# Earlier loads and rounding of the third FFN pair's weights in layers 0 to 2

### What is the reference?

```python
def ada_mod(cond, w, b):
    mod = jax.nn.silu(cond) @ w + b
    return tuple(m[:, None, :] for m in jnp.split(mod, N_MOD, axis=-1))

def conv_ffn(h, w_in, w_conv, b_conv, w_out):
    u = dwconv3(h @ w_in, w_conv, b_conv)      # depthwise width-3 conv over positions
    gate, val = jnp.split(u, 2, axis=-1)
    return (jax.nn.silu(gate) * val) @ w_out

# in every layer i:
xs = xs + g2s * conv_ffn(modulate(xs, sh2s, sc2s), w_ffn_in[i], w_ffn_conv[i], b_ffn_conv[i], w_ffn_out[i])
```

### What does the change do?

For layers 0 to 2 SyncE issues, after the second pair's weights, the third pair's weights (slots 0, 1) and only then the second and third pairs' modulation units (slots 2, 3). ScalarE rounds the third pair's weights within the first pair, each after the conv of the tile that used the buffer; before, it did so within the second pair. GpSimd's cuts follow the rounding. The order on VectorE, GpSimd and TensorE is as it was.

```diff
@@ SyncE
-            with sp.Fori(1, n_units // SLOTS) as i:
-                for s in range(SLOTS):
-
-                    sp.wait_ge(unit_done[s], i)
-                    sp.dma_start(raw[s][:], a["stream"][ds(i * SLOTS + s, 1)].rearrange("o p n -> (o p) n")
-                                 ).then_inc(raw_ready[s], 16)
+
+            def load(s, i):
+                sp.wait_ge(unit_done[s], i)
+                sp.dma_start(raw[s][:], a["stream"][ds(i * SLOTS + s, 1)].rearrange("o p n -> (o p) n")
+                             ).then_inc(raw_ready[s], 16)
+
+            def in_order(first, last):
+                with sp.Fori(first, last) as i:
+                    for s in range(SLOTS):
+                        load(s, i)
+
+            done = 1
+            for layer in range(DEPTH):
+                if ada_in_ffn(layer):
+                    start = ffn_start(layer) // SLOTS
+                    in_order(done, start + 1)
+                    for slots in ((0, 1), (2, 3)):
+                        for i in (start + 1, start + 2):
+                            for s in slots:
+                                load(s, i)
+                    done = start + 3
+            in_order(done, n_units // SLOTS)
@@ ScalarE, ffn
-                    def pair(i, z, gate, banks, ahead, conv_first=False, following=None):
+                    def pair(i, z, gate, banks, ahead, conv_first=False, following=None, early=False):
...
+                        def early_ring(k):
+
+                            if early:
+                                round_ring(k, n.unit // SLOTS + 3)
...
                         nc.scalar.activation(two(conv[0][:, 1:W + 1]), halves(banks[0]), ACT.Identity,
                                              bias=b1, scale=w1).then_inc(centered, 1)
+                        early_ring(0)
                         if conv_first:
                             ahead_ring(2, r + 1)
...
                         nc.scalar.activation(two(conv[1][:, 1:W + 1]), halves(banks[1]), ACT.Identity,
                                              bias=b1, scale=w1).then_inc(centered, 1)
+                        early_ring(1)
...
                     if part == 0:
-                        pair(0, 0, 0, acc, False)
-                        pair(1 // turn, 1 % turn, 1, sacc[::-1], True, True)
+                        pair(0, 0, 0, acc, False, early=turn == 1)
+                        pair(1 // turn, 1 % turn, 1, sacc[::-1], turn == 2, True)
```

More of the change, by code:

```diff
@@ L168, in extra, with ffn_start @@
     return EXTRAS.get(layer, {}).get(part, 0)
+def ffn_start(layer):
+    units = 0
+    for l in range(layer + 1):
+        units += {"fnet": len(fnet_units()) if l else N_FIRST, "pool": GROUPS,
+                  "mla": len(LATENT_SIZES) + HEADS // 2 * len(HEAD_SIZES) + KC}[MIXERS[l]]
+        if l < layer:
+            units += (4 if ada_in_ffn(l) else 2) * PAIRS + len(PARTS) * KC + sum(extra(l, part) for part in range(3))
+    return units
 class Counts:
```

### What does the profiler show before the change?

How to read it: one execution, slowest core, us unless ns; L and a number is a source line. 1 busy time by engine, 2 the same in 40 slices (tenths; PEclk the granted TensorE clock), 3 DMA queues, 4 the chain that set the end, 5 groups by cost and what they waited for, 6 DMA issues and landing times.

```text
span 2843.6 us, 45331 instructions
## 1 busy us (share of the span) xinstructions
PE 2609.1 (92%) x17139; PEld 2562.9 (90%) x17139; DVE 1606.5 (56%) x2741; ACT 918.8 (32%) x1369; POOL 832.9 (29%) x413
## 2 busy tenths in 40 slices
PE   7889999994699999988898889999999879999998
PEld 7879999994699999988887889999999878999997
DVE  5767667767773665655433345754656765313235
ACT  4133233243432332333322233322313434323232
POOL 0013433443233333422111112333333202333332
PEclk9889999997799999999988889999999999999999
DMA  7534344440143343411110011333434221222222
GB/s 264 179 105 156 111 155 144 152 163 17 60 148 104 133 139 127 163 61 64 45 45 31 30 45 60 135 124 112 147 118 147 88 70 60 74 74 74 74 74 75
DMA packets 84325, 294.90 MB, mean 104 GB/s; under 512 B 9776, under 2 KB 13424, under 8 KB 83952
## 3 DMA queue, kind: packets, MB, share of 16 engines
q1 hardware_dynamic: 77760, 283.15, 29.3%
q10 hardware_dynamic: 6448, 10.11, 1.0%
HBM read 290.29 MB, written 2.93 MB: 103 GB/s over the span
## 4 chain that ended last, share of the span: by engine, by line
PE 67%; issue 14%; DVE 9%; POOL 4%; ACT 3%; DMA 2%; ACTq 0%; DVEq 0%; POOLq 0%; SPq 0%
PE acc L635 62%; POOL w_lo L500 3%; PE sacc L635 3%; DMA raw<-in_stream 1%; PE sacc L857 1%; DVE x L1927 1%; DVE pt_lo L1845 1%; DVE rows L1796 1%; DVE rows L1803 1%; POOL res_ffn L500 1%; POOL w_next L500 1%; ACT w_hi L1187 1%; DVE first_products L2125 0%; DVE rows L1956 0%; DVE h_lo L1819 0%
## 5 line engine op out<-in xcount | busy, mean ns | idle before, releaser
L500 POOL TENSOR_TENSOR w_lo<-raw,w_hi 128x1024 fp32r<-128x1024 f32 (+3 forms) x317 | 720.2, 2277 | 1809.1 <-ACT w_hi L1187 1809.1
L635 PE MATMUL acc<-h_hi,w_hi 128*128 128x322 f32 x2880 | 908.0, 315 | 84.2 <-DVE x L1947 27.8
L635 PE MATMUL acc<-h_lo,w_hi 128*128 128x322 f32 x2880 | 902.5, 313 | 0.0
L635 PE MATMUL acc<-h_hi,w_lo 128*128 128x322 f32 x2880 | 901.4, 313 | 0.0
L635 PEld LDWEIGHTS acc<-h_hi,w_hi 128*128 128x128 f32 x2880 | 549.7, 191 | 94.3 <-issue 70.2
L635 PEld LDWEIGHTS acc<-h_lo,w_hi 128*128 128x128 f32 x2880 | 552.6, 192 | 0.2
L1187 ACT ACTIVATE w_hi<-raw 128x1024 fp32r<-128x1024 f32 (+2 forms) x283 | 293.0, 1036 | 795.2 <-PE acc L635 757.5
L635 PEld LDWEIGHTS acc<-h_hi,w_lo 128*128 128x128 f32 x2880 | 549.0, 191 | 0.0
L1969 DVE SCALAR_TENSOR_TENSOR products<-raw,cond 128x1024 f32<-128x1024 f32 x304 | 429.5, 1450 | 2.9 <-issue 2.5
L2024 DVE SCALAR_TENSOR_TENSOR conv<-acc,conv_w,conv 128x644 f32<-128x644 f32 x168 | 149.4, 889 | 375.3 <-ACT conv L1418 268.5
L635 PE MATMUL acc<-g_hi,w_hi 128*128 128x322 f32 x1120 | 350.0, 313 | 5.8 <-POOL w_lo L500 5.8
(11 more groups left out here) (250 smaller groups left out, 3667.1 us busy)
## 6 DMA issues: line engine op xcount, KB each, us to landing
raw<-in_stream SPq DMA_DIRECT2D x540, 512.0 KB, 3.3
x<-in_x ACTq DMA_DIRECT2D x1, 2576.0 KB, 12.2
cond<-in_cond ACTq DMA_DIRECT2D x2, 1024.0 KB, 5.6
out_y<-y ACTq DMA_DIRECT2D x2, 644.0 KB, 4.2
out_y<-y ACTq DMA_DIRECT2D x8, 161.0 KB, 2.6
rows<-in_rope ACTq DMA_DIRECT2D x1, 644.0 KB, 4.1
nyquist_raw<-in_nyquist ACTq DMA_DIRECT2D x1, 512.0 KB, 7.7
conv_w<-in_conv_w ACTq DMA_DIRECT2D x4, 88.0 KB, 2.3
```

What stands on the lines that cost most here:

```text
L500: done = nc.gpsimd.tensor_tensor(lo[:, cols], raw[slot][:, cols], hi[:, cols].bitcast(f32), ALU.subtract)
L635: done = nc.tensor.matmul(o, lhs[lp], rhs[rp][half], start=first and z == 0, stop=last and z == 2)
```

### What were the times without the change?

| | |
|---|---|
| time, median of 3 runs | 2845.12 us (2842.07 to 2845.81) |
| the profiled execution's own time, span | 2845.53 us, 2843.6 us |
| TensorE matmul busy | 2609.1 us (92%) |
| VectorE busy | 1606.5 us (56%) |
| ScalarE busy | 918.8 us (32%) |
| GpSimd busy | 832.9 us (29%) |
| ScalarE rounding of a weight unit, mean | 1036 ns |
| GpSimd cut of a weight unit, mean | 2277 ns |

### What was predicted before the run?

The prediction took VectorE's second conv step of the second pair's gate as the bound on TensorE's third pair in layers 0 to 2; between sums of -0.8 and +5.2 us it put 2846 us, 8 in 10 within 2841 to 2851.5.

### Did it help?

Run time stayed within half a per cent, up by 0.21%.

The changed kernel took 2850.9 us (median of 19 executions) against 2845.12 us: a ratio of 1.0021, 95% interval 1.0011 to 1.0031, or +6.0 us (3.1 to 8.8). Two of the 19, at 3062.26 and 4290.86 us, ran at a lower granted clock and count in that median only; the other 17 lie between 2846.55 and 2858.03 us with a median of 2849.84 us, and the ratio and its interval are from them.

What follows compares the result with a forecast made beforehand.

Steps and rivals of the forecast that it cites:

- one term: GpSimd's second cut against VectorE's next product in the first pair: -0.8 us or +5.2 us in sum over layers 0 to 2.
- the old wait: TensorE's stop before the third pair in layers 0 to 2, ended by GpSimd's low part: 13.56 us, taken out.
- a second one: Third pair's gate tile waits for VectorE's second conv step of the second pair's gate, at 217.20 us in layer 0.
- at most 6.6 us to win on the stops: Before the third pair, VectorE's conv step leaves only 1.40, 1.73 and 3.46 us to win in layers 0 to 2.
- the subtraction would collide with the products: GpSimd's first cut, 205.8 to 208.1 us in layer 0, makes VectorE's product of 206.51 us wait 1.6 us.
- a dead heat with a product: GpSimd's second cut asks at about 209.2 us in layer 0, level with VectorE's next product; either may go first.
- that branch: Cut goes first: VectorE's chain to the conv step about 3.9 us late; +2.5, +2.2, +0.5 us, in sum +5.2 us.
- the branch that did not come: Product goes first: VectorE's chain to the conv step about 1.9 us late; +0.5, +0.2, -1.5 us, in sum -0.8 us.
- The strongest way to slower: The cut wins in all three layers and delays the gated product too: 2851.5 us; slower was given 0.14.

### Why the prediction came out as it did

The prediction was 2846 us, 2841 to 2851.5, with 0.76 on a change within 0.2%. The time, 2850.9 us, lies near the upper end of the range. The ratio of 1.0021 is just past the 0.2%, on the side that was given 0.14; its interval, 1.0011 to 1.0031, leaves open on which side of 0.2% it lies. The mechanism was right; one term was set between two outcomes, of which the worse came, and TensorE's clock was left out.

**Main cause.** GpSimd's two subtractions for the third pair's weights, moved into the first pair, start 0.73 and 0.02 us ahead of two of VectorE's modulation products, and each makes its product wait until it is done: 2.76 and 3.46 us where 1.22 is normal. VectorE runs 3.8 us late from there, and TensorE, which may not start the third pair before VectorE has taken the second pair's gate tile, stands 6.16 us in each of three layers, 18.48 us in all against 13.56. With loads and rounding as in the change but these subtractions cut to 8 of 1024 columns, the products took 1.22 us, the stops 2.4 us, and the kernel 0.9972 of before (0.9960 to 0.9983), against 1.0021 for the change.

**That the old wait would go, and a second one stood right behind it: right.** The stops used to end with GpSimd's subtraction; now that is over by 209.3 us in layer 0, and the stop ends at 218.7 with VectorE's conv step. With TensorE let off the wait for the second pair's tiles and the subtractions left as they were, the stop went, and one of 3.1 to 3.4 us came a pair later, behind the same late engine (0.9996 of before). The forecast of at most 6.6 us to win on the stops by this change holds: without the subtractions' cost they fell by 6.4 us, from 13.56 to 7.20.

**That the subtraction would collide with the products: right in place and size, wrong in the weighing.** The second subtraction was called a dead heat with a product: in sum -0.8 us if the product won, +5.2 us if the subtraction won, and 2846 us was put between. The subtraction began 0.02 us ahead in layer 0 and won in all three layers: distances from ScalarE's first conv to TensorE's start on the third pair longer by 2.43, 2.12 and 0.38 us, +4.9 in sum, close to the +5.2 of that branch, which would have been 2850.3 us. The 2846 us lay nearer to the branch that did not come, and neither branch ends there. It was one race, repeated with the same timing in three layers, and not three draws; the rows of before could not tell who would win it, so the time lies in the range because the range held both branches, and not because the point was well chosen. The branch that did not come counted 1.9 us of delay for one collision put at 1.6 us; no row gives the 0.3 us between them.

**What the sum left out: TensorE's clock.** Behind the stop in layer 0 the granted clock was 0.50 for 3.3 us, its lower level, where it was 0.54 before. Its mean over 28 us around the stops was 0.94, 0.94 and 0.88 before and 0.88 in all three layers after. From the first conv to the fifth pair TensorE's work took 5.8 us longer in all, 0.9 us more than the stops; TensorE has no other stop in these stretches, so the 0.9 us is put down to the clock. The measured +6.0 us, 3.1 to 8.8, cannot tell 4.9 from 5.8.

**The strongest way to slower, that the subtraction wins in every layer and also delays the product of gate and value (2851.5 us), came half true:** it won in every layer, but that product kept its 0.83 us.

**Not seen at all:** SyncE's new code, which writes out two rounds of loads in each of the three layers, was worth 0.16% by itself when it issued them in the old order (0.9984 of before, 0.9971 to 0.9997): the third pair's load was issued 0.63 us sooner, and GpSimd's subtraction fell on VectorE's conv steps. The earlier loads gave that back, as they moved the subtraction onto a product: with them alone the kernel was at 1.0013 and, repeated, at 1.0003.

### What carries over to other kernels?

Before moving work of GpSimd to an earlier time, look at what VectorE does at that time: here a VectorE instruction with both inputs in SBUF and a GpSimd subtraction took turns by whole instructions, and the engine on the path was the one that waited. If the work must go there, put it beside steps that read PSUM, or issue it in pieces (in four pieces TensorE's start was 2.3 us sooner in each layer). Where a forecast hangs on which of two instructions asks first, give the two outcomes as two, and take the race as the same in every repetition of the stretch.

### What did the runs show of the hardware that was not expected?

- A lead of 0.02 to 0.03 us was enough: the subtraction of 2.40 us that began so far ahead of a product stretched it from 1.22 to 3.45 or 3.46 us, in each of three layers.
- A VectorE conv step of 644 columns that reads PSUM took 0.88 to 0.89 us with a GpSimd subtraction running beside it, as it does alone; a product of 1024 columns with both inputs in SBUF went from 1.22 to 3.37 us.
- Cut into four pieces, the same subtractions held a product up by 0.6 us at a time (1.78 and 1.76 us).
- TensorE's mean granted clock over the 28 us around a stop was 1.00 with stops of 2.38 to 2.44 us, 0.94 with 3.82 to 3.84 us, and 0.88 with 6.16 us. The length of the stop alone does not settle it: stops of 2.93 to 2.94 us gave 0.94, 1.00 and 0.94 in the three layers, and stops of 4.53 to 4.58 us gave 0.88, 0.94 and 0.88.
- SyncE issued a load 0.37 us after the one before it where the rounds were written out, and 0.86 us after it at the turn of a loop. With the order unchanged the third pair's weights were usable 1.1, 1.1 and 2.1 us sooner in the three layers; the issue accounts for 0.63 us of it, and the runs do not show the rest.
